# Expert queries in two token groups in plain f32, with part of them between the spread batches

## The diff under test

The queries are made in two groups of 256 tokens in plain f32: first all 16 blocks for the dense tiles (`pqT`, `peer_s`), then the same 16 for the late tiles (`pqL`, `peer_l`), for which the weights are loaded a second time. The weights are no longer split. Twelve of the late blocks follow at once; the last four and the first two U products of the dense steps stand between the spread batches. The late pieces of the first late head move behind the ranking of the dense heads. The first gelus come after the gates of the spread batches. Some buffers change place.

```diff
+LATE_FIRST = 12
+U_FIRST = 2 * (2 * PEER_H - LATE_FIRST)
...
     for f in range(2 * PEER_H):
-        pieces += cut(("pq", f), ins["peer_w_q"][f], P, KD, "split", ("pqT", f))
+        pieces += cut(("pq", f), ins["peer_w_q"][f], P, KD, "plain", ("pqT", f))
+    for f in range(2 * PEER_H):
+        pieces += cut(("pql", f), ins["peer_w_q"][f], P, KD, "plain", ("pqL", f))
...
-                    query(f, ((0, d_hi), (1, d_hi), (0, d_lo)), first=True, last=True)
...
+            def query(name, piece, f, tokens, ks):
+
+                w = raw(piece, f, 0)
+                if ks[0] == 0:
+                    start(name, f)
+                    arrived(pe, piece, f, 0)
+                o = ps[:, jobs(name, f)[0], 0:DT]
+                for k in ks:
+                    if name == "pqT" and f == 0:
+                        drained(pe, "xT_d", k)
+                    mm = pe.matmul(o, w[:, k, :], hT[:, k, tokens], start=(k == 0), stop=(k == KD - 1))
+                if ks[-1] == KD - 1:
+                    end(mm, name, f)
...
             for f in range(2 * PEER_H + 1):
+                if f < 2 * PEER_H:
+                    query("pqT", "pq", f, EARLY, ALL)
                 if f >= 1:
+                    key_scores("pqT", "peer_s", f - 1, f - 1)
...
+            for f in range(LATE_FIRST):
+                query("pqL", "pql", f, LATE, ALL)
+                if f >= 1:
+                    key_scores("pqL", "peer_l", f - 1, f - 1)
...
-            with pe.Fori(0, RSTEPS // 2) as turn:
-                for s in range(2):
-                    spread_gates(turn * 2 + s, s)
+            for m in range(RSTEPS):
+                spread_gates(m, m % 2)
+                f, half = LATE_FIRST + m // 2, m % 2
+                if f < 2 * PEER_H:
+                    query("pqL", "pql", f, LATE, ALL[half * 4:half * 4 + 4])
+                    if half == 1:
+                        key_scores("pqL", "peer_l", f - 1, f - 1)
+                elif m < U_FIRST + 2 * PAIR:
+                    if m == U_FIRST:
+                        key_scores("pqL", "peer_l", f - 1, f - 1)
+                    n, j = divmod(m - U_FIRST, PAIR)
+                    dense_u(n, 16, range(j, j + 1))
...
-                if 1 <= h <= 5:
-                    late_piece(0, h - 1)
...
-            late_piece(0, 5)
+            for f in range(2):
+                drained(dve, "peer_l", f)
+            for piece in range(4):
+                late_piece(0, piece)
...
             for m in range(RSTEPS):
                 one_hots(0, m)
+                if 1 <= m <= 4:
+                    late_piece(0, 3 + m)
...
             act.sem_inc(spread_kept, 2)
+            for m in range(RSTEPS):
+                keep_gates(0, m)
+                f = LATE_FIRST + m // 2
+                if m % 2 == 1 and f < 2 * PEER_H:
+                    keep_query("pqL", "peer_l", f)
+                    keep_late(f - 1)
+                if m == U_FIRST:
+                    keep_late(f - 1)
             for n in range(2):
                 gelu(n)
-            for m in range(RSTEPS):
-                keep_gates(0, m)
...
-            low_parts(split_at["pq", 0, 0] + 2)
+            low_parts(len(splits))
             stream_rsqrt(3)
...
-                low_parts(split_at["pq", 2 * h, 0] + 8)
```

More of the change, by code:

```diff
@@ L111, in add, with put @@
     def add(self, *key):
-        b = self.turn % NB
+        self.put(self.turn % NB, *key)
+        self.turn += 1
+    def put(self, b, *key):
         self.number[key] = len(self.number)
@@ L115, in add @@
         self.uses[b] += 1
-        self.turn += 1
     def skip(self, banks):
@@ L227, in plan_jobs @@
             jobs.add("peer_s", f - 1)
[L228 to L232, removed]
+    for i in range(GATHERED * 2):
+        jobs.add("h2", i)
+    for f in range(LATE_FIRST):
+        jobs.add("pqL", f)
+        if f >= 1:
+            jobs.add("peer_l", f - 1)
+    for i, b in enumerate((4, 5, 1)):
+        jobs.put(b, "pairs", i)
+    for f in range(LATE_FIRST, 2 * PEER_H + 1):
+        if f < 2 * PEER_H:
+            jobs.put(f % 2, "pqL", f)
+        jobs.put(2 + f % 2, "peer_l", f - 1)
     return jobs, units
@@ L380, in network @@
         x_hi = parts("x_hi", "hT", 0, KD, T)
-        d_hi, d_lo = parts("x_hi_d", "work", 0, KD, T), parts("x_lo_d", "work", 18432, KD, T)
         x_lo = {"a": parts("x_lo_a", "xres", 0, KD, T), "b": parts("x_lo_b", "work", 4096, KD, T),
@@ L422, in network @@
         c_od = [W(0, 512), W(512, 512), tables[:, 2048:2560], tables[:, 2560:3072]]
-        d_xn, d_qT, d_s = W(0, NT, D), W(4096, 2, T), W(5120, 4, DENSE, NKEYS)
+        d_xn, d_qT = W(0, NT, D), W(23552, 4, DT)
+        d_s = [W(5120 + g * DT, DENSE, NKEYS) for g in range(PEER_H)] + \
+              [W(2048 + g * DT, DENSE, NKEYS) for g in range(PEER_H)]
         EK = NE * TOPK
@@ L436, in network @@
         late_s = xres[:, :, :].rearrange("p t (f u n) -> p (t f) u n", u=GATHERED, n=NKEYS)
-        keys = W(16384, 2 * PEER_H, NKEYS)
+        keys = W(20480, 2 * PEER_H, NKEYS)
         kept = [hT[:, k, 0:GATHERED * P] for k in range(KD)]
-        iT, jT = kept[0][:, 0:P].bitcast(F16), kept[0][:, P:2 * P].bitcast(F16)
-        gT = [kept[1][:, 0:P].bitcast(F16), kept[1][:, P:2 * P].bitcast(F16)]
+        iT, jT = xres[:, 0, 0:P].bitcast(F16), xres[:, 0, P:2 * P].bitcast(F16)
+        gT = [xres[:, 0, 2 * P:3 * P].bitcast(F16), xres[:, 0, 3 * P:4 * P].bitcast(F16)]
         by_slot = lambda v: v[:, 0:GATHERED * SLOTS].rearrange("p (h u k) -> p h u k", u=GATHERED, k=TOPK)
-        eidx, g_late, r_a, r_coef = by_slot(kept[3].bitcast(U32)), by_slot(kept[4]), by_slot(kept[5]), by_slot(kept[6])
+        eidx = by_slot(consts[:, NKEYS:NKEYS + GATHERED * SLOTS].bitcast(U32))
+        g_late = by_slot(consts[:, NKEYS + GATHERED * SLOTS:NKEYS + 2 * GATHERED * SLOTS])
+        r_a, r_coef = by_slot(kept[5]), by_slot(kept[6])
         e_sum = kept[7][:, 0:GATHERED * PEER_H].rearrange("p (h u) -> p h u", u=GATHERED)
@@ L477, in network @@
         g_rest = spare[:, 0:DT]
-        experts = [ring[:, r * D:(r + 1) * D] for r in range(NRING)] + [W(9216 + r * D, D) for r in range(NEXPERTS - NRING)]
+        experts = [ring[:, r * D:(r + 1) * D] for r in range(NPIECE, NRING)] + \
+                  [W(9216 + r * D, D) for r in range(NEXPERTS - NRING)] + [ring[:, r * D:(r + 1) * D] for r in range(NPIECE)]
         bank_full = [sem(f"bank_full{b}") for b in range(NB)]
@@ L488, in network @@
         o_high = sem("o_high")
-        d_high = sem("d_high")
-        d_made = sem("d_made")
         x_low = sem("x_low")
@@ L562, in network @@
         gate_part = sem("gate_part")
-        ranked = sem("ranked")
         u_loaded = [sem(f"u_loaded{b}") for b in range(2)]
@@ L660, in _ @@
                         sp.dma_start(xres[:, t, :], ins["x"][t * P:(t + 1) * P, :]).then_inc(x_again, 16)
-            full(sp, "peer_s", 2 * PEER_H - 1)
             u_rows = ins["u_steps"].rearrange("n p c -> p n c")
@@ L674, in _ @@
                 load_u(n, n)
+            full(sp, "peer_l", 2 * PEER_H - 1)
             sp.wait_ge(picked, 2 * PEER_H - 1)
@@ L1020, in _ @@
             stream_transposes("xT_d", d_xn, 3)
[L1022 to L1041, removed]
-            for f in range(2 * PEER_H + 1):
[L1043 to L1047, removed]
-                    query(f, ((0, d_hi), (1, d_hi), (0, d_lo)), first=True, last=True)
-                if f >= 1:
[L1050 to L1065, removed]
@@ new lines, in key_scores @@
+            def key_scores(queries, name, g, buf):
+                drained(pe, queries, g)
+                o = start(name, g)
+                for t in range(DENSE):
+                    mm = pe.matmul(o[:, t * NKEYS:(t + 1) * NKEYS], d_qT[:, buf % 4, t * P:(t + 1) * P],
+                                   keys[:, g, :], start=True, stop=True)
+                end(mm, name, g)
+            ALL, EARLY, LATE = range(KD), slice(GATHERED * P, T), slice(0, GATHERED * P)
+            pe.wait_ge(keys_loaded, 16)
@@ new lines, in _ @@
+            for f in range(2 * PEER_H + 1):
+                if f < 2 * PEER_H:
+                    query("pqT", "pq", f, EARLY, ALL)
+                if f >= 1:
+                    key_scores("pqT", "peer_s", f - 1, f - 1)
+            for i in range(GATHERED * 2):
+                t, half = i // 2, i % 2
+                o = start("h2", i)
+                for k in range(4):
+                    mm = pe.transpose(o[:, k * P:(k + 1) * P], hT[:, half * 4 + k, t * P:(t + 1) * P], ident[:])
+                end(mm, "h2", i)
@@ new lines, in _ @@
+            for f in range(LATE_FIRST):
+                query("pqL", "pql", f, LATE, ALL)
+                if f >= 1:
+                    key_scores("pqL", "peer_l", f - 1, f - 1)
+            pe.wait_ge(picked, 2 * PEER_H - 1)
+            for i in range(3):
+                pe.wait_ge(routed, 3 if i == 2 else 2)
+                o = start("pairs", i)
+                src = r_sel[:, i, :, :, :] if i < 2 else r_g
```

(92 more changed lines are left out.)

## What the kernel has to compute

```python
q = (hb @ w_q).reshape(C, PEER_HEADS, 2, PEER_DK_HALF)
s = jnp.einsum('thpd,hpnd->thpn', q, sub_keys).astype(jnp.float32)
sv, si = lax.top_k(s, PEER_TOPK)
cand = sv[:, :, 0, :, None] + sv[:, :, 1, None, :]
cidx = si[:, :, 0, :, None] * PEER_NKEYS + si[:, :, 1, None, :]
...
fv, fpos = lax.top_k(cand, PEER_TOPK)
eidx = jnp.take_along_axis(cidx, fpos, axis=-1).reshape(C, PEER_HEADS * PEER_TOPK)
g = jax.nn.softmax(fv, axis=-1).reshape(C, PEER_HEADS * PEER_TOPK)
u = u_tab[eidx]
a = jax.nn.gelu(jnp.einsum('ted,td->te', u, hb).astype(jnp.float32), approximate=False)
coef = (g * a).astype(hb.dtype)
vv = v_tab[eidx]
return jnp.einsum('te,ted->td', coef, vv)
```

## Baseline

| | |
|---|---|
| median of three runs | 2138.32 us (2136.71 to 2141.98) |
| profiled execution | 2135.0 us, span 2133.2 us |
| TensorE busy | 1980.6 us (93%) |
| VectorE busy | 1497.4 us (70%) |
| GpSimd busy | 1119.2 us (52%) |
| ScalarE busy | 468.9 us (22%) |
| DMA | 520.75 MB, mean 244 GB/s |
| granted TensorE clock, mean | 0.974 |

### Profiler output for the unedited kernel

How to read it: one execution, slowest core, us unless ns; L and a number is a source line. 1 busy time by engine, 2 the same in 40 slices (tenths; PEclk the granted TensorE clock), 3 DMA queues, 4 the chain that set the end, 5 groups by cost and what they waited for, 6 DMA issues and landing times. The chain is left out here.

```text
span 2133.2 us, 27747 instructions
## 1 busy us (share of the span) xinstructions
PE 1980.6 (93%) x10024; PEld 1464.4 (69%) x10024; DVE 1497.4 (70%) x3140; ACT 468.9 (22%) x920; POOL 1119.2 (52%) x921
## 2 busy tenths in 40 slices
PE   7999999999999998899956999999999999999896
PEld 6888866878898875677844666666666666666563
DVE  3673034342543596747999998989989898978768
ACT  4122223133453325534312010100101010010000
POOL 4354432427103743234746867665766757566562
PEclk9999999999999999999976999999999999999998
DMA  9565423523101312022136999999999999999996
GB/s 248 164 229 186 132 69 132 193 92 116 50 6 51 118 35 87 1 85 93 40 144 224 414 413 414 414 414 413 413 414 412 413 413 413 413 413 413 409 414 245
DMA packets 127763, 520.75 MB, mean 244 GB/s; under 512 B 13953, under 2 KB 18481, under 8 KB 110897
## 3 DMA queue, kind: packets, MB, share of 16 engines
q0 software_dynamic: 73728, 268.47, 31.9%
q1 hardware_dynamic: 47952, 240.66, 30.3%
q10 hardware_dynamic: 5984, 10.44, 2.1%
HBM read 512.17 MB, written 7.34 MB: 244 GB/s over the span
## 5 line engine op out<-in xcount | busy, mean ns | idle before, releaser
L2277 POOL TENSOR_TENSOR w_lo<-ring,w_hi 128x1024 fp32r<-128x1024 f32 (+2 forms) x132 | 313.3, 2381 | 442.3 <-ACT w_hi L1962 415.7
L1092 PE MATMUL ps<-work,tmp 128*128 128x512 f32 x1024 | 466.7, 610 | 20.6 <-DVE tmp L1907 20.6
L1081 PE MATMUL ps<-hT,work 128*128 128x256 f32 x2048 | 454.1, 380 | 4.8 <-DMA work<-in_u_steps 4.8
L1081 PEld LDWEIGHTS ps<-hT,work 128*128 128x128 f32 x2048 | 390.2, 191 | 84.8 <-issue 34.6
L1092 PEld LDWEIGHTS ps<-work,tmp 128*128 128x128 f32 x1024 | 194.2, 194 | 247.0 <-issue 225.8
L2357 POOL DMA_INDIRECT ring<-in_peer_u,hT x136 | 181.9, 1338 | 86.2 <-issue 35.3
L2357 POOL DMA_INDIRECT ring<-in_peer_v,hT x138 | 172.6, 1251 | 100.8 <-DVE tables L1887 52.6
L1962 ACT ACTIVATE w_hi<-ring 128x1024 fp32r<-128x1024 f32 (+2 forms) x132 | 137.3, 1045 | 400.9 <-PE ps L771 293.6
L771 PE MATMUL ps<-w_hi,x_hi 128*128 128x512 f32 (+2 forms) x544 | 208.2, 383 | 1.1 <-DVE tmp L1423 1.1
L771 PE MATMUL ps<-w_lo,x_hi 128*128 128x512 f32 (+2 forms) x544 | 207.2, 381 | 0.0
L2357 POOL DMA_INDIRECT work<-in_peer_u,hT x120 | 155.5, 1296 | 70.0 <-issue 29.6
(11 more groups left out here) (342 smaller groups left out, 3242.5 us busy)
## 6 DMA issues: line engine op xcount, KB each, us to landing
work<-in_u_steps SPq DMA_DIRECT2D x64, 1024.0 KB, 8.0
work<-in_peer_v SPq DMA_DIRECT2D x64, 1024.0 KB
ring<-in_a_w_in SPq DMA_DIRECT2D x48, 512.0 KB, 4.3
ring<-in_ada_w SPq DMA_DIRECT2D x48, 512.0 KB, 4.8
ring<-in_a_w_out SPq DMA_DIRECT2D x16, 512.0 KB, 3.8
ring<-in_b_w_in SPq DMA_DIRECT2D x16, 512.0 KB, 4.1
ring<-in_peer_w_q SPq DMA_DIRECT2D x16, 512.0 KB, 3.3
ring<-in_c_in SPq DMA_DIRECT2D x12, 512.0 KB, 3.8
```

What stands on the lines that cost most here:

```text
L1081: mm = pe.matmul(ps[:, 4 + s, j * DT:(j + 1) * DT], u_ring[:, s, j, k, :], hT[:, k, GATHERED * P:T], start=(k == 0), stop=(k == KD - 1))
L1092: mm = pe.matmul(ps[:, 2 * t + half, :], tmp[:, s, j * DT + t * P:j * DT + (t + 1) * P], v_ring[:, s, j, half * BANK:(half + 1) * BANK], s ...
L2277: pool.tensor_tensor(w_lo[q % NPIECE][:, 0:n], ring[:, at:at + n], w_hi[q % NPIECE][:, 0:n], ALU.subtract).then_inc(w_split, 1)
```

## Measured

Change in run time: -0.3%.

| | before | after |
|---|---|---|
| median | 2137.26 us (16 runs) | 2132.06 us (16 runs) |
| ratio, 95% interval | | 0.997 (0.9959 to 0.998) |
| profiled execution, span | 2133.2 us | 2126.6 us |
| TensorE busy, 960 to 1160 us | 152.78 us | 181.25 us |
| VectorE busy, 960 to 1160 us | 177.31 us | 164.42 us |

The change takes 6.4 us (4.3 to 8.8) off by the ratio, where 19 were forecast. One run of after took 3974.24 us, for a reason that no trace here shows, and the ratio leaves it out.

A forecast was written before the change was run, and what follows sets the result against it. VectorE bounds the stretch before the dense loop, transfers the loop. Scores 14.5 us sooner plus 9 us less stretching give 23.5 gross; less 2 for the gelu and 2 for batches, about 19.5 off 2138.3: 2119 us, between 2111 and 2128.

The forecast's parts named there:

- VectorE bounds the stretch ahead of the dense loop: Ranking of the eight dense heads, routing and one-hots: VectorE sets the pace, ranking from 986.62 to 1096.58 us.
- the transfers rule the loop: Dense loop from 1147.17 us: transfers at 413 GB/s, share 1.02, set its time, so its end moves with its start.
- the ranking gets shorter: Ranking of eight dense heads: 92.5 of 110.0 us needed undisturbed; the other 17.5 us are late pieces, small waits and stretching.
- slowing beside GpSimd: VectorE's ranking: small waits and instructions stretched beside GpSimd's splits of the query weights, about 9 us, would go.
- the first scores come about 14.5 us sooner: First two score blocks: ready about 9 us after the transposes, near 972 us, 14.5 us earlier.
- a 256-column f32 product costs 7.07/32 = 0.22 us: TensorE's query products: 0.22 us each, so 128 of them make 28 us for one group of tokens.
- 57 us: TensorE's query products: the forecast cost for both groups of tokens together.
- TensorE hold up the spread batches by 2 us in all: Spread batches: a few run longer than VectorE needs and a U half-step a little, 2 us given back.
- the gelu behind the last batch costs about 2 us: In front of the dense loop: the first gelu now follows the last spread batch, about 2 us given back.
- The forecast's strongest rival: Loop's first loads held back 20 us by 8.4 MB of refetched weights, clock low: 2141 us; no separate chance given.
- half a query takes twice as long at the low clock: Spread batches: half a query adds 0.9 us at full clock, twice that at the low clock TensorE will have fallen to.

## Review

### Why the prediction was wrong

The kernel became faster, by 0.3% (2137.26 to 2132.06 us, ratio 0.997, 0.9959 to 0.998), where 19 us were forecast. The main cause of the gap: the plain-f32 products cost twice what was counted, so TensorE, and no longer VectorE alone, sets the pace between the spread batches, and more than half of the gain is waited away there. With half of the query and U products left out, which gives them the forecast's cost, the kernel took 2114.47 us beside 2138.97 us for the kernel before.

- That VectorE bounds the stretch ahead of the dense loop held for the kernel before, and that the transfers rule the loop held after too. In all seven kernels profiled (before, after and five variants) it took 984.4 to 986.3 us from the loop's start to the end, at 413 GB/s, while that start moved by up to 24 us. The end moves with the start.
- That the ranking gets shorter was right, and its size too. It fell from 109.96 to 92.29 us. The late pieces that moved out give 8.3 us of this back in the batches. What is left, with the 1.4 us that routing saved, is 10.7 us: a wait for scores of 1.4 us, and some 9 us of slowing beside GpSimd, where 9 were forecast. By the trace before, 5.5 us of these fell on one late piece and 3.4 us on the heads. Putting ten subtractions back on GpSimd lengthened the ranking by 9.8 us, to 102.10 us, and brought the time to 2141.24 us beside 2137.96 us before: GpSimd's work slows the ranking, by more than the whole change yields. All of these 9.8 us fell on the heads, so that the two totals agree is partly luck.
- That the first scores come about 14.5 us sooner was too much: they came 10.6 us sooner (26.25 to 15.63 us behind the last normalisation, VectorE's last pass over the input of this layer). With half of the products they came 14.3 us sooner. How much of the 10.6 us comes from making the dense tiles' queries first and how much from the missing splits no run separates.
- The step that failed is a term of the sum: "a 256-column f32 product costs 7.07/32 = 0.22 us". In the trace before, the U products of one step stand as 32 matmul records in 7.07 us, but they belong to 16 calls: one U step is 2 times 8 calls. A call costs 0.44 us. A query block of 8 calls over 256 tokens takes 3.45 us and two groups 6.9 us, where the three fp32r passes over all 512 tokens, 24 records 0.227 us apart, took 5.4 us. All the query products were busy for 120.3 us after and 93.2 us before: the change adds TensorE work where the forecast saw 57 us. The Trainium skill says, on the page "FP8 and Floating Point Precision", section "TensorE Precision Notes", that true FP32 takes four passes through the array. The trace fits this if an fp32r product, which stands as one record, is one pass: 0.44 us for 256 columns against 0.227 us for 512 columns of fp32r is a factor of 3.9 for one column. No run here shows the passes themselves.
- The forecast had TensorE hold up the spread batches by 2 us in all; at twice the cost of a call it was 11.9. Half a query adds 1.8 us at full clock and a U half-step 3.5, not 0.9 and 1.8; a batch with a U half-step comes every 4.34 us, where VectorE needs 2.14. With three quarters of all products between the batches left out, the batches took 46.37 instead of 58.24 us and the kernel 2119.51 us; with the U products alone thinned out, 48.91 us and 2121.29 us.
- That the gelu behind the last batch costs about 2 us was right: VectorE waited 3.76 us at the loop's start, 1.82 us before. The 3.76 us hold the load of the gelu's table, 1.28 us, which before ran ahead of the batches.
- The forecast's strongest rival, that the second fetch of the weights holds up the loop's loads, did not come about: DMA bytes rose by 8.5 MB, and yet the loop's start followed TensorE's work in each of the runs that took products away. The clock did not set the time either: it was granted at 0.85 between 960 and 1060 us and 0.77 in the next 100 us with half of the products, and that kernel was the fastest. That half a query takes twice as long at the low clock was right (3.56 us against 1.81 from start to start), but such halves ran mostly beside VectorE's late pieces.
- Where the products stand matters little. With all sixteen late blocks ahead of the batches VectorE waited 5.56 and 6.44 us for routing instead, and the time was 2130.78 us.

The sum with the measured terms, from the last normalisation to the loop's start: scores 10.6 us sooner, ranking and routing 19.0 us shorter, less 8.3 us of late pieces, 11.9 us of waits on TensorE and 1.9 us of gelu, is 7.5 us. The stretches differ by 7.6 us and the two profiled spans by 6.6 us, since the code ahead ended 1.6 us later and the loop took 0.6 us less.

### What to carry to other kernels

Before a cost per call is taken from a row, count the calls of the source that stand behind the records of that row: here one plain-f32 matmul is two records, and the sum was out by the same factor. Three fp32r passes over 512 columns were cheaper for TensorE than plain f32 over the same columns (5.4 against 6.9 us a block), so dropping the split cost TensorE time here, and the gain came from the other engines and from earlier scores. When work is put into another engine's gaps, compare the period of the gaps (2.14 us, 1.1 of it free) with the whole piece; a longer piece made the engine that had been idle the one that is waited for.

### What the runs showed of the hardware

- Ten GpSimd subtractions of 128x1024 (4.67 us a pair), put back on it, lengthened VectorE's ranking by 9.8 us, though VectorE's `MAX8` instructions beside them kept their length. The cost comes later: the subtractions delay the picks, GpSimd's next work, into VectorE's two-input additions (0.41 to 1.53 us).
- TensorE's waits of 3.23 and 3.94 us ahead of the first spread batch were followed by a lower granted clock: 0.74 between 1080 and 1100 us, between the levels of 1.2 and 2.4 GHz. The first half query then took 3.76 us, a later one 1.97 us. VectorE's long waits on TensorE (2.56 and 2.11 us) come later, in a stretch granted at the full clock (1.00 from 1110 to 1133 us), when its late pieces no longer cover TensorE's work; only its first wait, of 0.25 us, stands right behind a half query at the low clock. TensorE's timeline after:

```profile
1080.82 0.45 PE L1080 MATMUL ps<-ident,work 128*128 128x128 f32 x2 [3.23 <-DVEq L1821]
...
1085.20 1.03 PE L1090 MATMUL ps<-ysum,ring 128*128 128x32 f16 x32 [3.94 <-DVE ysum L1851]
1086.07 3.76 PE L1043 MATMUL ps<-hT,ring 128*128 128x256 f32 x8
```
